# Gathering modulation units by fours in one accumulation of a two-block transformer kernel

## The edit

In the five later modulations the units are gathered in groups: the eight of the up product as two groups of four, the four of the down product as two groups of two. The condition vectors now stand at columns 6 and 7 of a row of 38 columns of which the others are zero, and a unit takes a view of 32 columns that starts at 6 - 2 x its place in the group, so that its two results land in rows of their own (0 and 1, 2 and 3, ...). All units of a group accumulate in the same 128x256 region; it is evicted once, after the last unit, and summed once, by two matmuls with up to eight selecting columns instead of two. The evicted tile has one buffer instead of two. The twelve units at the start keep their way.

```diff
@@ constants @@
+GROUPS = 4
-CONSTS = [("eps", 1), ("sel", 2), ...
+CONSTS = [("eps", 1), ("sel", 8), ...
-        if r % 32 < 2:
+        if r % 32 < 8:
             c[r, COFF["sel"] + r % 32] = 1.0
-        cond = sb("cond", [P, DC, 32])
+        cond = sb("cond", [P, DC, 38])
-        ada_ev = core[:, 4096:4608].rearrange("p (b f) -> p b f", b=2)
+        ada_ev = core[:, 4096:4352]
@@ TensorE @@
-            def partials(out, w):
+            def partials(out, w, row=0, first=True, last=True):
                 for c in range(DC):
                     j = c % 4
-                    mm = pe.matmul(out[32 * j:32 * j + 32, :], cond[:, c, :], w[:, c * 256:(c + 1) * 256],
-                                   start=(c < 4), stop=(c >= 4))
+                    mm = pe.matmul(out[32 * j:32 * j + 32, :], cond[:, c, 6 - 2 * row:38 - 2 * row], w[:, c * 256:(c + 1) * 256],
+                                   start=(first and c < 4), stop=(last and c >= 4))
...
-            def ada_part(m, h, b):
+            def ada_part(m, h, b, row, first, last):
                 pe.wait_ge(ada_landed[b], h * 16 + (16 * (UNITS // 2 * m) + 16))
-                partials(psum[STAT][:, 0:256], ada_w[:, b, :]).then_inc(ada_mm, 1)
-            def ada_sum(m, g, b):
-                pe.wait_ge(ada_out, ada_count(m, g) + 1)
+                partials(psum[STAT][:, 0:256], ada_w[:, b, :], row, first, last).then_inc(ada_mm, 1)
+            def ada_sum(m, group, g, rows):
+                pe.wait_ge(ada_out, group + (GROUPS * m + 1))
                 for q in range(2):
-                    mm = pe.matmul(psum[MISC][:, bass.ds(g * 4 + 2 * q, 2)], ada_ev[:, b, q * 128:(q + 1) * 128], sel,
+                    at = psum[MISC][:, bass.ds(g * 4, 4 * rows)].rearrange("p (v f) -> p v f", f=4)
+                    mm = pe.matmul(at[:, :, 2 * q:2 * q + 2], ada_ev[:, q * 128:(q + 1) * 128], sel[:, 0:2 * rows],
                                    start=True, stop=True)
@@ TensorE, up product @@
-                                ada_part(m, i * 2 + u // 2, u % 2)
+                                ada_part(m, i * 2 + u // 2, u % 2, u, u == 0, u == 3)
                         mm.then_inc(slots_used, 1)
-                        if m is not None and not isinstance(n, int):
-                            ada_sum(m, n, u % 2)
+                        if m is not None and not isinstance(n, int) and u == 3:
+                            ada_sum(m, i, i * 4, 4)
@@ TensorE, down product @@
-                            ada_part(m, i + 4, u // 2)
+                            ada_part(m, i + 4, u // 2, u // 2, u == 0, u == 2)
                     mm.then_inc(slots_used, 1)
-                    if m is not None and u % 2 == 0:
-                        ada_sum(m, i * 2 + (8 + u // 2), u // 2)
+                    if m is not None and u == 2:
+                        ada_sum(m, i + 2, i * 2 + 8, 2)
@@ ScalarE @@
-            def ada_take(m, g, b):
+            def ada_take(m, g):
                 act.wait_ge(ada_mm, ada_count(m, g) + 1)
-                act.activation(ada_ev[:, b, :], psum[STAT][:, 0:256], ACT.Copy).then_inc(ada_out, 1)
+                act.activation(ada_ev, psum[STAT][:, 0:256], ACT.Copy).then_inc(ada_out, 1)
...
-                            ada_take(m, n, u % 2)
+                            if u == 3:
+                                ada_take(m, n)
                             load_ada(m, n + 2, u % 2)
...
-                            ada_take(m, 8 + n // 2, (n // 2) % 2)
+                            if n % 4 == 2:
+                                ada_take(m, 8 + n // 2)
@@ VectorE @@
-            dve.tensor_scalar(cond[:, :, 0:2], ctmp[:, :, :], 0.5, None, ALU.mult).then_inc(cond_done, 1)
+            dve.tensor_scalar(cond[:, :, 6:8], ctmp[:, :, :], 0.5, None, ALU.mult).then_inc(cond_done, 1)
...
-                        dve.wait_ge(ada_summed, UNITS * (m + 1))
+                        dve.wait_ge(ada_summed, GROUPS * (m + 1))
```

More of the change, by code:

```diff
@@ L116 @@
 PW = dict(PARAMS)
-CONSTS = [("eps", 1), ("sel", 2), ("ident", 128), ("ones", 128), ("identc", 64), ("level", 2 * LEVELS * 64), ("incl", 2 * 128)]
-NFIRST = 1 + 2 + 128 + 128
+CONSTS = [("eps", 1), ("sel", 8), ("ident", 128), ("ones", 128), ("identc", 64), ("level", 2 * LEVELS * 64), ("incl", 2 * 128)]
+NFIRST = 1 + 8 + 128 + 128
 COFF = {}
@@ L265, in build @@
         eps = con[:, COFF["eps"]:COFF["eps"] + 1]
-        sel = con[:, COFF["sel"]:COFF["sel"] + 2]
+        sel = con[:, COFF["sel"]:COFF["sel"] + 8]
         hid_hi = hid_r[:, 0:11 * T].rearrange("p (c t) -> p c t", t=T)
@@ L685, in ada_pair_sum @@
                 for e in range(4):
-                    mm = pe.matmul(psum[MISC][:, 8 * p + 2 * e:8 * p + 2 * e + 2], ada_pair[:, p % 4, e * 128:(e + 1) * 128], sel,
+                    mm = pe.matmul(psum[MISC][:, 8 * p + 2 * e:8 * p + 2 * e + 2], ada_pair[:, p % 4, e * 128:(e + 1) * 128], sel[:, 0:2],
                                    start=True, stop=True)
                 mm.then_inc(head_summed, 1)
-            def ada_part(m, h, b):
+            def ada_part(m, h, b, row, first, last):
                 pe.wait_ge(ada_landed[b], h * 16 + (16 * (UNITS // 2 * m) + 16))
-                partials(psum[STAT][:, 0:256], ada_w[:, b, :]).then_inc(ada_mm, 1)
-            def ada_sum(m, g, b):
-                pe.wait_ge(ada_out, ada_count(m, g) + 1)
+                partials(psum[STAT][:, 0:256], ada_w[:, b, :], row, first, last).then_inc(ada_mm, 1)
+            def ada_sum(m, group, g, rows):
+                pe.wait_ge(ada_out, group + (GROUPS * m + 1))
                 for q in range(2):
-                    mm = pe.matmul(psum[MISC][:, bass.ds(g * 4 + 2 * q, 2)], ada_ev[:, b, q * 128:(q + 1) * 128], sel,
+                    at = psum[MISC][:, bass.ds(g * 4, 4 * rows)].rearrange("p (v f) -> p v f", f=4)
+                    mm = pe.matmul(at[:, :, 2 * q:2 * q + 2], ada_ev[:, q * 128:(q + 1) * 128], sel[:, 0:2 * rows],
                                    start=True, stop=True)
```

## What the kernel has to compute

```python
cond_x = jax.nn.silu(c)
cond_c = jax.nn.silu(c_ctx)
for i in range(DEPTH):
    mx = (cond_x @ ada_w[i] + ada_b[i]).reshape(n_batch, 3, 3, 1, d)
    mc = (cond_c @ ada_w[i] + ada_b[i]).reshape(3, 3, d)
    x = x + FFN_RESIDUAL * mx[:, 0, 2] * _swiglu(
        _modulated_norm(x, norm_g[i, 0], mx[:, 0, 0], mx[:, 0, 1]), ffn_w1[i, 0], ffn_w2[i, 0])
    ctx = ctx + FFN_RESIDUAL * mc[0, 2] * _swiglu(
        _modulated_norm(ctx, norm_g[i, 0], mc[0, 0], mc[0, 1]), ffn_w1[i, 0], ffn_w2[i, 0])
    ...
```

## Baseline

| | before |
|---|---|
| median of 3 runs | 3282.64 us (3277.35 to 3283.25) |
| profiled execution: time, span | 3281.89 us, 3280.1 us |
| mean granted TensorE clock, share of full | 0.973 |
| TensorE matmul busy | 3077.8 us (94%) |
| VectorE busy | 1353.9 us (41%) |
| ScalarE busy | 1131.0 us (34%) |
| GpSimd busy | 1545.2 us (47%) |
| chain that ended last | PE 62%, POOL 18%, issue 13%, DVE 4%, ACT 2% |
| line 672 (the units' products) in that chain | 2% |

### One profiled run, no edit

The page is one execution under the profiler, slowest core; times in us unless marked ns, Lnnn a source line. Parts: engine busy times, 40 slices in busy tenths (PEclk is TensorE's granted clock), DMA queues, the critical chain, the costliest instruction groups (busy, mean ns, idle before and its releaser), DMA issues.

```text
span 3280.1 us, 56094 instructions
## 1 busy us (share of the span) xinstructions
PE 3077.8 (94%) x23316; PEld 2683.6 (82%) x23316; DVE 1353.9 (41%) x2522; ACT 1131.0 (34%) x1753; POOL 1545.2 (47%) x1191
## 2 busy tenths in 40 slices
PE   6999999999998899999999979898999999999998
PEld 4787778888887677787778867798987999987998
DVE  3221347655554421234222356424455552455452
ACT  2222223322222222222222244433454564444563
POOL 1444444411112344443445441487872688563686
PEclk8999999999999899999999989999999999999899
DMA  7434322210000344433432231254542455341453
GB/s 298 167 122 166 126 88 102 81 37 2 2 3 17 127 144 147 163 126 137 150 113 103 84 109 35 78 183 141 190 150 69 141 173 186 130 162 59 140 175 131
DMA packets 58923, 390.16 MB, mean 119 GB/s; under 512 B 6480, under 2 KB 7760, under 8 KB 21360
## 3 DMA queue, kind: packets, MB, share of 16 engines
q1 hardware_dynamic: 49472, 322.07, 28.4%
q10 hardware_dynamic: 9072, 64.25, 5.7%
q0 software_dynamic: 192, 1.18, 0.1%
HBM read 386.42 MB, written 1.05 MB: 118 GB/s over the span
## 4 chain that ended last, share of the span: by engine, by line
PE 62%; POOL 18%; issue 13%; DVE 4%; ACT 2%; DMA 0%; POOLq 0%; ACTq 0%; DVEq 0%
POOL ring_lo L2487 18%; PE bank L637 15%; PE bank L638 15%; PE bank L639 15%; PE bank L672 2%; PE bank L1174 1%; PE bank L890 1%; PE bank L893 1%; PE bank L878 1%; DVE core L2394 1%; PE bank L1079 1%; PE bank L1185 1%; PE bank L699 1%; PE bank L1067 1%; PE bank L817 0%
## 5 line engine op out<-in xcount | busy, mean ns | idle before, releaser
L2487 POOL TENSOR_TENSOR ring_lo<-ring,w_hi 128x512 fp32r<-128x512 f32 (+1 forms) x832 | 1093.8, 1345 | 1241.9 <-ACT w_hi L1331 1241.5
L639 PE MATMUL bank<-h_hi,ring_lo 128*128 128x256 f32 (+1 forms) x3384 | 1118.9, 331 | 0.0
L637 PE MATMUL bank<-h_hi,w_hi 128*128 128x512 f32 (+1 forms) x2448 | 864.9, 353 | 52.0 <-POOL ring_lo L2487 29.0
L638 PE MATMUL bank<-h_lo,w_hi 128*128 128x512 f32 (+1 forms) x2448 | 850.0, 347 | 0.0
L639 PEld LDWEIGHTS bank<-h_hi,ring_lo 128*128 128x128 f32 x3384 | 653.4, 193 | 59.6 <-issue 0.5
L637 PEld LDWEIGHTS bank<-h_hi,w_hi 128*128 128x128 f32 x2448 | 470.1, 192 | 130.8 <-issue 50.6
L1331 ACT ACTIVATE w_hi<-ring 128x2048 fp32r<-128x2048 f32 (+2 forms) x226 | 395.2, 1749 | 411.6 <-PE bank L639 325.8
L638 PEld LDWEIGHTS bank<-h_lo,w_hi 128*128 128x128 f32 x2448 | 471.0, 192 | 52.9
L639 PE MATMUL bank<-hid_r,ring_lo 128*128 128x256 f32 (+1 forms) x1088 | 364.3, 335 | 0.0
L1925 DVE SCALAR_TENSOR_TENSOR core<-core,bank 128x512 f32<-128x512 f32 (+1 forms) x88 | 54.6, 621 | 653.5 <-ACT core L1399 653.5
L637 PE MATMUL bank<-hid_r,w_hi 128*128 128x512 f32 (+1 forms) x808 | 289.9, 359 | 2.3 <-POOL ring_lo L2487 2.3
(11 more groups left out here) (392 smaller groups left out, 4496.0 us busy)
## 6 DMA issues: line engine op xcount, KB each, us to landing
ring<-w SPq DMA_DIRECT2D x88, 1024.0 KB, 4.9
zbuf<-ada_later ACTq DMA_DIRECT2D x60, 1024.0 KB, 4.8
ring<-up SPq DMA_DIRECT2D x48, 1024.0 KB, 4.8
ring<-w SPq DMA_DIRECT2D x64, 704.0 KB, 4.1
ring<-mla_in SPq DMA_DIRECT2D x24, 1024.0 KB, 4.8
ring<-down SPq DMA_DIRECT2D x32, 768.0 KB, 4.3
ring<-dn_in SPq DMA_DIRECT2D x16, 1024.0 KB, 4.8
ring<-ada SPq DMA_DIRECT2D x12, 1024.0 KB, 12.2
```

What stands on the lines that cost most here:

```text
L637: pe.matmul(out, a[0], b[0], start=start, stop=False)
L638: pe.matmul(out, a[0], b[1], start=False, stop=False)
L639: return pe.matmul(out, a[1], b[0], start=False, stop=stop)
L2487: ins = pool.tensor_tensor(like(ring_lo[:, r, a:b], part), like(ring[:, r, a:b], part), part.bitcast(F32), ALU.subtract)
```

## On the chip

The edit saved 0.54% of the run time.

The kernel after takes 3264.1 us (median of 8 runs, 3258.56 to 3273.95), the kernel before in the same comparison 3279.01 us (8 runs, 3276.72 to 3283.25). The medians are 14.9 us apart. The timed ratio is 0.9946 with a 95% interval of 0.9932 to 0.9961: faster by about 17.7 us, with 12.8 to 22.3 us inside the interval. The profiled execution took 3259.69 us.

A forecast was written before the change was run, and what follows sets the result against it. The prediction took TensorE as the bound where the change acts: 3282.6 us, less 18.8 us for forty sums, plus 0.2 us for the wider remaining sums, gives 3264 us, with a range of 3258 to 3271 us.

The forecast's parts named there:

- What sets the pace: In the changed stretches TensorE was taken as the bound, busy 288.32 of 290 us and 322.14 of 330 us.
- The evictions and the waits for them: 40 of 60 evictions on ScalarE, 384 ns each, were said to lie off the path, their removal giving nothing back.
- The price of a sum: On TensorE's stream each sum was said to cost 0.47 us, so the 40 removed make 18.8 us.
- The twenty sums that remain: On TensorE these were said to move eight columns instead of two, with 0.2 us allowed in all.
- The four records of a sum: On TensorE these were put at 0.34 us or so, mostly the load of the stationary.
- the base: Time of the whole kernel before, taken as 3282.6 us, from which the forecast subtracted its gain.
- The way to the other side: Over the changed 620 us, a granted clock four hundredths lower would cost 25 us and end at 3289 us.

## Review

### Why the prediction was right, and what of it was off

The main cause of the measured outcome: 40 sums, each two small float32 matmuls, left TensorE's stream in stretches where TensorE was busy 97 to 99% of the time. With the sums alone left out, all 60 evictions and the waits for them kept, the kernel took 0.9945 of the time before (interval 0.9924 to 0.9966); with the whole change it took 0.9946; with the 40 sums put back into the changed kernel, evictions still gathered, it took 0.9991 (0.9976 to 1.0006).

- What sets the pace. The prediction took TensorE as the bound where the change acts, from 288 busy us of 290, and so counted every microsecond taken from it in full. Right: the sums go from five feed-forward halves, eight from each, and with the sums alone left out two of these halves, at the full granted clock, lost 4.05 and 4.07 us of their 203.5 us.
- The evictions and the waits for them were put at nothing, as off the path and with no idle time of TensorE before the sums. Nearly right: beside the kernel that lacks only the sums, the changed kernel is another 0.16 to 0.20 us shorter in each half, about 0.9 us in all, against about 20 us for the sums. What part of these 0.9 us is the evictions, and what the waits or the registers that go with them, was not separated.
- The price of a sum was read as 0.47 us, from two matmuls of one line one product apart, with and without a sum between them. This term was a little too small: the halves give 0.51 us. The window of one product closes too early, because the products behind it still start 0.235 us apart instead of 0.227 us. Forty sums are worth 20.3 us at the full clock, not 18.8.
- The twenty sums that remain were taken to move eight columns each and were given 0.2 us; ten of them move eight and ten move four. In the trace a sum with eight moving columns and one with two take the same 1.14 and 1.15 us from product to product, so this term is nothing that can be seen. The four records of a sum were put at 0.34 us or so; from the first of them to the next product the trace has 0.36 us, and a sum behind another takes 0.445 us.
- The forecast of 3264 us and the median of 3264.1 us agree better than the terms do, and that is luck. The forecast took 18.6 us from 3282.6 us, the median of three runs; over eight runs the median of the kernel before is 3279.0 us, so the base was 3.6 us too high, and the medians moved by 14.9 us, 3.7 us less than forecast. The other measures of the gain are 17.7 us by the timed ratio (12.8 to 22.3 us), 18.4 us by the five halves of the two traces, and 21.2 us if all five had gained what two of them gained at the full clock.
- The way to the other side was a lower granted clock, all over the changed stretches. The runs do not show it: the mean grant was 0.968 to 0.973 in the eight executions of the kernel after and 0.968 to 0.973 in nineteen of the kernel before. In the last of the five halves the profile shows 0.96 after and 0.97 before, and that half gained 2.1 us instead of 4.2; but it had 0.98 with the sums put back and 0.97 with the sums left out, so these single traces do not tie the grant to the change.

Why a matmul that moves two columns costs so much: in the kernel with each sum made four times a record of the sum follows the one before it every 0.112 us (1.34 us for twelve), and a record of the large product, with 512 columns moved, every 0.227 us. So a record with two columns moved costs half as much as one with 512. Other float32 matmuls of the kernel before show what the spacing goes with. The timeline of TensorE has sixteen records in a row with one column moved (L794), sixteen with 128 (L833), and eight with a stationary of 64x64 (L900):

```profile
518.88 1.84 PE L794 MATMUL bank<-con,core 128*128 128x1 f32 x16
520.58 0.49 PE L637 MATMUL bank<-h_hi,w_hi 128*128 128x512 f32 x1
...
682.20 1.95 PE L833 MATMUL bank<-big 128*128 128x128 f32 x16
683.98 0.72 PE L851 MATMUL bank<-big 128*128 128x128 f32 x5
...
715.34 0.68 PE L900 MATMUL bank<-core 64*64 64x64 f32 x8
```

One column takes 1.70 us for sixteen records and 128 columns take 1.78 us, 0.11 us each, so up to there the columns moved hardly count. With the smaller stationary, one such record being 0.22 us long, the starts are (0.68 - 0.22) / 7 = 0.066 us apart. So what a sum mostly pays for goes with its four stationaries of 128x128; rows and columns of the stationary were not varied one by one. The trace's own records of the load last 190 ns (median) for the 128 columns of the sum's stationary and 110 ns for the 32 columns of a unit's product. The Trainium skill's page "TensorE: Matmul & The Clock Gate", section "LDWEIGHTS (loading the stationary operand)", gives the load of a stationary as its number of columns over 1.2, in ns; 128 columns make about 107 ns by that, as an estimate. The spacing of 0.112 us in the trace is close to it; the load's own records are longer, but their difference, 80 ns for 96 columns, is what the page's rate gives.

### What to carry to other kernels

Where TensorE is the bound, count the small matmuls between the large ones by their stationaries, not by the columns that they move: here each sum, two matmuls with 128x128 stationaries, cost 0.51 us for two columns and, by the one pair of rows compared, no more for eight. Several small results that need the same turning can be accumulated into rows of one tile through shifted views of a stationary with zeros, as long as these zeros stand in columns that are loaded anyway; then one turn serves all. Here the units' products took the same before and after, 379 ns in the median. To check a gain of half a per cent, cut the trace at marks that both kernels have, and compare stretches with the same granted clock: here two of the five feed-forward halves agreed within 0.02 us on a gain of 4.2 us, while a stretch that the change did not touch differed by 7.3 us.

### What was not expected of the hardware

The stretch behind the last modulation is the same work in all five kernels that were traced (before, after, and the three of the experiments), and it took 1542.5 to 1555.5 us at a mean granted clock of 0.96 or 0.97. These 13 us are nearly three quarters of the timed effect. They do not rise with the number of sums ahead of the stretch: 1542.7 us in the kernel after and 1542.5 us with the sums left out, 1550.0 us in the kernel before and 1555.5 us with the sums put back, but 1548.6 us with each sum made four times. With one trace of each kernel, whether the stretch differs between kernels or only between executions stays open, and so does what makes the grant fall there. By contrast the two whole halves with the full grant repeat closely: 203.48 and 203.50 us in the kernel before, 199.43 and 199.43 us with the sums gone.
